# Spreading the mLSTM's window rows by DMAs from a DRAM scratch instead of by TensorE

**Trace summary.** The page is one execution under the profiler, slowest core; times in us unless marked ns, Lnnn a source line. Parts: engine busy times, 40 slices in busy tenths (PEclk is TensorE's granted clock), DMA queues, the critical chain, the costliest instruction groups (busy, mean ns, idle before and its releaser), DMA issues. The chain is left out here.

```text
span 875.0 us, 14990 instructions; the slowest of 8 cores (867.3 to 875.0 us)
## 1 busy us (share of the span) xinstructions
PE 845.4 (97%) x6320; PEld 800.3 (91%) x6320; DVE 420.6 (48%) x719; ACT 288.3 (33%) x471; POOL 15.7 (2%) x34
## 2 busy tenths in 40 slices
PE   4999899999999999999999899999999999999997
PEld 2788889989999899998999899999999998999996
DVE  5979671145511555116441477664235312365554
ACT  5574333223422144121432234032203424232223
POOL 0000000000000000000002000000000000000000
PEclk9999999999999999999999899999999999999999
DMA  9510132001310013100122965127787571899980
GB/s 242 175 49 1 49 115 79 1 1 50 145 49 2 1 49 145 50 1 1 49 97 65 303 217 197 49 97 249 253 290 255 187 269 63 273 335 343 333 304 25
DMA packets 19753, 119.37 MB, mean 136 GB/s; under 512 B 3652, under 2 KB 4164, under 8 KB 6248
## 3 DMA queue, kind: packets, MB, share of 16 engines
q1 hardware_dynamic: 18312, 115.76, 38.4%
q0 software_dynamic: 944, 2.13, 0.7%
q10 hardware_dynamic: 432, 0.52, 0.2%
HBM read 117.87 MB, written 0.52 MB: 135 GB/s over the span
## 5 line engine op out<-in xcount | busy, mean ns | idle before, releaser
L493 PE MATMUL ps<-whi,zhi 128*128 128x256 f32 (+1 forms) x608 | 175.0, 288 | 2.6 <-issue 2.2
L493 PE MATMUL ps<-wlo,zhi 128*128 128x256 f32 (+1 forms) x608 | 172.8, 284 | 0.0
L493 PE MATMUL ps<-whi,zlo 128*128 128x256 f32 (+1 forms) x608 | 172.7, 284 | 0.0
L493 PEld LDWEIGHTS ps<-whi,zhi 128*128 128x128 f32 x608 | 117.4, 193 | 4.1 <-issue 2.7
L493 PEld LDWEIGHTS ps<-wlo,zhi 128*128 128x128 f32 x608 | 117.4, 193 | 0.6 <-issue 0.2
L493 PEld LDWEIGHTS ps<-whi,zlo 128*128 128x128 f32 x608 | 117.4, 193 | 0.0
L1332 DVE TENSOR_TENSOR wlo<-raw,whi 128x1024 fp32r<-128x1024 f32 x40 | 48.6, 1224 | 140.0 <-ACT whi L903 139.8
L493 PE MATMUL ps<-zw,raw 128*128 128x130 f32 (+1 forms) x832 | 96.3, 275 | 0.0
L493 PEld LDWEIGHTS ps<-zw,raw 128*128 128x128 f32 x832 | 94.8, 191 | 0.3
L493 PE MATMUL ps<-zhi,whi 128*128 128x512 f32 x208 | 81.2, 397 | 11.6 <-ACT whi L903 11.6
L493 PE MATMUL ps<-zlo,whi 128*128 128x512 f32 x208 | 81.0, 396 | 2.0 <-DVE zlo L1418 2.0
(11 more groups left out here) (366 smaller groups left out, 1290.1 us busy)
## 6 DMA issues: line engine op xcount, KB each, us to landing
raw<-in_w_UA SPq DMA_DIRECT2D x11, 1024.0 KB, 9.7
rawd<-in_w_DN SPq DMA_DIRECT2D x11, 1024.0 KB, 8.3
raw<-in_w_MG SPq DMA_DIRECT2D x6, 1024.0 KB, 4.9
raw<-in_w_UG SPq DMA_DIRECT2D x6, 1024.0 KB, 9.1
raw_late<-in_w_UG SPq DMA_DIRECT2D x5, 1024.0 KB, 9.9
xall<-in_x_all SPq DMA_DIRECT2D x8, 512.5 KB, 14.2
raw<-in_w_K SPq DMA_DIRECT2D x4, 1024.0 KB, 6.3
raw<-in_w_B SPq DMA_DIRECT2D x4, 1024.0 KB, 8.3
```

The lines of the kernel that those rows point to most:

```text
L493: return pe.matmul(o, l, r, start=start, stop=stop)
```

**Old kernel.**

| what | before |
|---|---|
| median of the runs | 876.0 us |
| the profiled execution's own time | 877.16 us |
| its span, slowest core (core 6) | 875.0 us |
| the other cores' spans | 867.3 to 874.4 us |
| PE busy, share of the span | 97% |
| DVE busy | 48% |
| ACT busy | 33% |
| POOL busy | 2% |
| DMA, mean over the span | 136 GB/s |

**Computes.**

```python
bcum = jnp.cumsum(fc, axis=-1)
log_d = jnp.where(causal, bcum[..., :, None] - bcum[..., None, :] + ic[..., None, :], -jnp.inf)
m_inter = bcum + m_st[..., None]
m_t = jnp.maximum(m_inter, jnp.max(log_d, axis=-1))
dmat = jnp.exp(log_d - m_t[..., None])
sc = jnp.einsum('bhtd,bhsd->bhts', qc, kc) * dmat
w_inter = jnp.exp(m_inter - m_t)
num = jnp.einsum('bhts,bhsv->bhtv', sc, vc) + w_inter[..., None] * jnp.einsum('bhtk,bhkv->bhtv', qc, c_st)
den = jnp.sum(sc, axis=-1) + w_inter * jnp.einsum('bhtk,bhk->bht', qc, n_st)
hc = num / jnp.maximum(jnp.abs(den), jnp.exp(-m_t))[..., None]
```

**Change tried.** The list `STEPS` loses its six `mb` steps, and the constant `row_select` is no longer loaded. Instead, POOL writes the rows to a DRAM scratch in six small DMAs, during the first stage, and reads them back in the second stage with three DMAs whose source repeats the eight rows on each of the 128 partitions: to `E` after `Q` 1, to `qw` after level 1, and to `em` after level 3. DVE and ACT do their parts of the rows as an extra behind the steps `O` 1, `O` 2 and level 6 (`ROW_WORK`).

```diff
-          ("mc",), ("O", 1), ("mb", 0, 0), ("hL", 3), ("O", 2), ("mb", 0, 1), ("hL", 4), ("O", 3), ("mb", 2, 0), ("mb", 2, 1), ("hL", 5),
-          ("HG", 0), ("hL", 6), ("mb", 1, 0), ("mb", 1, 1), ("mSA",), ("HG", 1), ("hXA",), ("hXB",), ("hT",), ("hx",), ("mN", 0), ("mN", 1),
+          ("mc",), ("O", 1), ("hL", 3), ("O", 2), ("hL", 4), ("O", 3), ("hL", 5), ("HG", 0), ("hL", 6), ("mSA",), ("HG", 1), ("hXA",), ("hXB",), ("hT",), ("hx",), ("mN", 0), ("mN", 1),
...
+ROW_WORK = {("O", 1): [(0, 0)], ("O", 2): [(0, 1)], ("hL", 6): [(1, 0), (1, 1)]}
...
+        row_dram = nc.dram_tensor("window_rows", (2 * ML_HEADS, 3, WIN + 1), F32, kind="Internal").ap()
...
-                    for t, src in ((sel, A["row_select"]), (lmask[:], A["level_mask"]), (cmask[:, :, 1:], A["causal_mask"][:, 0, :, 0:WIN - 1])):
+                    for t, src in ((lmask[:], A["level_mask"]), (cmask[:, :, 1:], A["causal_mask"][:, 0, :, 0:WIN - 1])):
...
-                if kind == "mb":
-
-                    pe.wait_ge(late_ld, 48)
-                    pe.wait_ge(w_wm, 1)
-                    w = WIN + (j == 1)
-                    for h in range(ML_HEADS):
-                        ins = mm(two(n, 2 * w)[:, h // 2, h % 2 * w:(h % 2 + 1) * w], sel[:, a[1], h], rowr[:, j, 0:w], True, True)
-                    return ins
...
-                elif kind == "mb" and j == 2:
-                    done(n)
-                    A_(em[:, a[1]].rearrange("p (b h) t -> p b (h t)", b=2), two(n, 2 * WIN), ACT.Copy).then_inc(em_done, 1)
-                    release(n, em_done, a[1] + 1)
...
+                if j == 1:
+
+                    pool.wait_ge(w_wm, 2)
+                    for d in range(2):
+                        for i, w in enumerate((WIN, WIN + 1, WIN)):
+                            pool.dma_start(row_dram[d * ML_HEADS:(d + 1) * ML_HEADS, i, 0:w], rowr[BWD * d:BWD * d + ML_HEADS, i, 0:w]).then_inc(rows_out, 16)
...
+            spread = lambda i, w: bass.AP(row_dram.tensor, i * (WIN + 1), [[0, P], [3 * (WIN + 1), 2 * ML_HEADS], [1, w]])
+            pool.wait_ge(rows_out, 96)
...
+            pool.wait_ge(pe_done, AT[("Q", 1)] + 1)
+            pool.dma_start(E[:].rearrange("p d h t -> p (d h) t"), spread(0, WIN)).then_inc(e_in, 16)
             pool.wait_ge(pe_done, AT[("hL", 1)] + 1)
+            pool.dma_start(view(qw, 0, [2 * WIN, 2 * ML_HEADS], [1, WIN + 1]), spread(1, WIN + 1)).then_inc(qw_in, 16)
+            pool.wait_ge(pe_done, AT[("hL", 3)] + 1)
+            pool.dma_start(em[:].rearrange("p d h t -> p (d h) t"), spread(2, WIN)).then_inc(em_done, 16)
             pool.dma_start(xw[:], A["x_win"]).then_inc(xw_ld, 16)
...
+                        dve.wait_ge(c_col, 1)
+                        dve.wait_ge(e_in, 16)
+                        line(TT(E[:, d], E[:, d], bc(ccol[:, BWD * d:BWD * d + ML_HEADS].rearrange("p (h o) -> p h o", o=1), [P, ML_HEADS, WIN]), ALU.add))
+                        dve.wait_ge(late_ld, 32)
+                        line(TT(E[:, d], E[:, d], view(cmask, d * WIN, [0, ML_HEADS], [1, WIN]), ALU.min))
+                        dve.sem_inc(e_arg, 1)
+                        return
                     dve.wait_ge(qk_ready, 8)
...
+                    dve.wait_ge(qw_in, 16)
+                    even, odd = [view(qw, (d * KT + i) * WIN, [2 * WIN, ML_HEADS], [1, WIN]) for i in range(2)]
+                    q_even, q_odd = [view(qT, i * WIN, [2 * WIN, ML_HEADS], [1, WIN]) for i in range(2)]
+                    line(dve.tensor_copy(eh[:, d], view(qw, d * KT * WIN + WIN, [2 * WIN, ML_HEADS])))
+                    line(TT(odd, q_odd, even, ALU.mult))
+                    line(TT(even, q_even, even, ALU.mult))
```

More of the change, by code:

```diff
@@ L317, in build @@
                 Xf = sb("Xf", [P, 2, HG_HEADS, WIN], F32, c1)
-                xf0 = Xf[:]
-                sel = bass.AP(xf0.tensor, 0, [[xf0.ap[0][0], ROWS], [ML_HEADS * P, 2], [P, ML_HEADS], [1, P]])
                 Xx = sb("Xx", [P, 2, HG_HEADS, 2], F32, c1)
@@ L406, in build @@
                              "p_done", "m_h", "m_sq")]
+        rows_out, e_in, qw_in = [sem(n) for n in ("rows_out", "e_in", "qw_in")]
         y_m, y_h, mem_sq, mem_z, mem_hi, mem_lo, kx_done, vx_done, mg_done, x2_done, nsq, nrs, u_done = [
@@ L991, in window_rows @@
                 act.wait_ge(w_rows, 1)
-                A_(rowr[:, 1], rowr[:, 1], ACT.Exp)
+                A_(rowr[:, 1], rowr[:, 1], ACT.Exp).then_inc(w_wm, 1)
                 A_(rowr[:, 2, 0:WIN], rowr[:, 2, 0:WIN], ACT.Exp).then_inc(w_wm, 1)
@@ L1236, in step @@
                     act.wait_ge(fin_st, 32)
+                for row, d in ROW_WORK.get((kind, *a), []):
+                    if row == 0:
+                        act.wait_ge(e_arg, d + 1)
+                        A_(E[:, d], E[:, d], ACT.Exp).then_inc(e_exp, 1)
                 for h in FREED_BY.get((kind, *a), []) if kind != "KX" else ():
@@ L1735, in step @@
                         TT(yh[:], yh[:], rs2[:], ALU.mult).then_inc(y_h, 1)
-                elif kind == "mb" and j == 0:
+                elif kind == "mb":
                     d = a[1]
[L1739 to L1755, removed]
-                    dve.wait_ge(qk_ready, 8)
[L1757 to L1763, removed]
@@ new lines, in step @@
+                    if j == 0:
+                        dve.wait_ge(c_col, 1)
+                        dve.wait_ge(e_in, 16)
+                        line(TT(E[:, d], E[:, d], bc(ccol[:, BWD * d:BWD * d + ML_HEADS].rearrange("p (h o) -> p h o", o=1), [P, ML_HEADS, WIN]), ALU.add))
+                        dve.wait_ge(late_ld, 32)
+                        line(TT(E[:, d], E[:, d], view(cmask, d * WIN, [0, ML_HEADS], [1, WIN]), ALU.min))
+                        dve.sem_inc(e_arg, 1)
+                        return
@@ L1786, in step @@
                     done(n)
-                    dve.wait_ge(em_done, 2)
+                    dve.wait_ge(em_done, 16)
                     src = two(n, 3 * WIN).rearrange("p d (i t) -> p d i t", i=3)
@@ L1901, in step @@
                         STT(y[:, c], pair_of(n)[:, c], fin[:, 0:1], gfin[:, c], ALU.mult, ALU.mult).then_inc(y_done, 1)
+                for row, d in ROW_WORK.get((kind, *a), []):
+                    step(n, "mb", row, d)
                 for h in FREED_BY.get((kind, *a), []):
```

1 line of the change is left out of this document (removed).

**Predicted.** PE was taken as the bound, with DVE arriving together with it in the last stage: 4.15 (tree) + 0.6 (`HQ` 3 load) - 0.1 (row products) = 4.65 us, so 871.4 us against the median 876.0; range 868.6 to 876.8.

**Effect.** Change in run time: -0.77%.

The changed kernel ran in 868.28 and 869.24 us, against 876.0, 875.91 and 874.77 us of the kernel before: a ratio of 0.9923, 95% interval 0.9899 to 0.9947, about 6.7 us less. The forecast was 871.4 us, 0.5% less, with a range from 868.6 to 876.8.

The account below looks back on a forecast made before the run.

Parts of the forecast that it names:

- rival 1: Ahead of `mN` 0: PE keeps all 6.14 us, if DVE's row products become 2 us shorter; 869.3 us, chance 0.07.
- What leaves PE ahead of hXA: The `mb` steps leaving PE's stream: 6.14 us together, 4.15 ahead of level 6, counted whole, and 1.99 behind it.
- the cadence: PE in the tree: one level and one panel take 5.56 us, PE and not DVE setting the pace.
- The new wait for DVE: PE waits 2.1 us for DVE's row products ahead of `mN` 0, so the 1.99 us there count as nothing.
- Rival 2: Behind the one-column products: PE's new rest makes the low-clock stretch last as long again, 1.7 us more, 873.1 us; chance 0.14.
- the sign of being wrong that it named: PE's granted clock below full for clearly longer than before, where three windows of 2 us lost 1.7 us.
- row_select: SP's queue ahead of `HQ` 3's panel: one load less shortens PE's wait for its weights by 0.6 us, between 0 and 0.82.
- The reads: POOL's three reads take 9 us each, bounds 5.6 to 25.5, and cost nothing; `E` has 21.5 us of cover.
- within 10 us: Sign of being right: `E`'s read lands within 10 us.
- Rival 3: All partitions reading the same bytes are served slowly, 24.7 us a read; `em` late, up to 887 us; chance 0.12.
- The writes: POOL's six writes in the first stage, ahead of head 1's halo copies, cost nothing, 24 us ahead of the first read.
- Rivals 1 and 4: The latter: DVE holds levels 3 to 5, so the time stays at 875 to 876 us; chance 0.05.

Follow-up runs that it names:

- row1_only: The kernel before with only row 1 spread by a DMA read (`mb` 1 off PE; `mb` 0, `mb` 2, `row_select` stay): 1.0009 of the kernel before.
- rows_early: The changed kernel with DVE's row products of row 1 moved into its waits behind `O` 3 and level 5: 0.9945 of the kernel before; on another chip 892.46 against 901.31 us.
- one_go: The changed kernel with its three reads issued together behind `Q` 1: median 891.85 us against 901.31 of the kernel before on that chip.
- e_late: The changed kernel with `E`'s read issued behind `O` 0 and `qw`'s behind `Q` 1 in its place: 1.0007 of the kernel before.
- sel_back: The changed kernel with `row_select` loaded again ahead of `HQ` 3's panel, though nothing reads it: median 917.84 us against 922.66 of the kernel before.
- after_again: The changed kernel as it stands, run beside the kernel before on a third chip: 0.9874 of the kernel before.

**Why the prediction came out as it did.**

The path held in the main: the tree gained, and the steps behind `hXA` gave row 1's time back. The time was met less well than the range suggests. 868.28 and 869.24 us lie below the forecast's own 871.0 to 872.5, where rival 1 had put the time (869.3), and rival 1's mechanism did not come about. In the account above the change is worth 0.66 + 6.93 - 2.26 = 5.33 us against 4.65: the tree gave 0.79 more, `HQ` 3 0.06 more, and the stretch behind `hXA` gave back 0.17 more. The 1.03 us that come ahead of the change are chance.

**What leaves PE ahead of hXA: 6.14 us forecast, 6.93 measured.** The mechanism held: no idle time between levels, DVE 1.7 us ahead (forecast 1.9). The step that was mis-sized is the cadence, 5.36 us instead of 5.56. The forecast took it from a level and a panel of the kernel before, next to an `mb` step. Without that neighbour the level takes 1.95 us instead of 2.05, and the score products 1.96 instead of 2.06. So the price of an `mb` step from its start to the next start left out what it cost the matmuls around it, some 0.8 us in all. The one 36-row product that stays in the changed kernel (`ident,rowc`, 511.73) has such neighbours too: level 2 ahead of it takes 511.73 - 509.86 = 1.87 us to the next start and `O` 1 behind it 3.68, where level 3 takes 1.79 and `O` 2 3.57. That the 36-row weights do this is argued from these rows; no run separated it.

**The new wait for DVE: 2.1 us forecast, 1.80 + 0.28 = 2.08 measured.** The row products took 3.63 us (forecast 3.6). The rest stands two steps ahead of where the sum had it: `hT` waits for the pair of `mSA`, `hx` for that of `HG` 1. `mN` 0 waits for nothing and starts 0.52 us behind the end of DVE's copy (545.70), not 0.11; PE's small steps in between, at the lower clock, are what it follows. As DVE does all this in order, the size came out the same. `row1_only` shows that row 1 is worth nothing by itself on its chip, `rows_early` that the rest is DVE's products in order: moved, it is gone.

**Rival 2, a longer low clock behind the rest: in part.** Four windows of 2 us lie below full instead of three, a loss of 3.4 us by the forecast's way of counting instead of 1.7; so the sign of being wrong that it named did show. But PE does little in the first, where it rests. From `hXA` to `ho` 0 the cores take 2.26 us more, 0.4 beyond their mean rest of 1.86, not 1.7. The Trainium skill (TensorE: Matmul & The Clock Gate, Part 1) has activity release the throttled state; the sign agrees (0.59, 0.50, 0.50 and 0.70 behind the rest), and the measurement sets the size.

**row_select: 0.6 us forecast, about 1.6 measured over the profiles.** The wait gave 0.72. The step stopped at the wait: `HQ` 3's work behind it mostly runs at the lower clock, and without the load it took 0.86 us less. In the result's own two profiles the two are smaller, 0.21 and 0.45; that their sum meets the forecast's 0.6 is luck, as the wait alone was meant.

**The reads: 9 us forecast, 12.4 to 13.7 measured on core 2,** inside 5.6 to 25.5; "within 10 us" missed on every core for `E`. It cost nothing, as the cover was long enough: `E` came at 494.02 + 12.4 = 506.4, 8.8 us ahead of its use. Rival 3 (21 us and more, and a slower kernel) did not come about; the 24.3 us of `one_go` show that the third of three reads in one go is that slow. From the Trainium skill's 22.5 GB/s for a port (SBUF — State Buffer, A bandwidth-pool intuition that's wrong) the estimate was 23.6 us a read if one port served them; at 12.4 us the measurement differs, and it decides. `e_late` shows the other half: a landing of 12.2 us with 18 us less cover made DVE wait, and nothing was left of a gain on the kernel before.

**The writes: nothing forecast.** POOL issued the six at 182.73 in 2.98 us and they landed in 1.5. They wait for the rows, and head 1's first halo copy, behind them, starts at 184.9 us instead of 170.7 (means of the cores); the next copies keep their distance of 1.03 us to the kernel before, so nothing was held up. Rivals 1 and 4 are out: the rest is there, and so is the gain.

**What to carry to other kernels.**

A step that leaves the bounding engine is worth its time, plus what its neighbours then save (0.8 us beside 6.14 here, the cause argued), less what the engine behind it then keeps waiting; look for idle slots of that engine ahead of the wait, as `rows_early` did. Price a load by the wait it causes and by the low clock behind that wait. Ask at which clock the rest of the stretch then runs: on two chips here the tree ran at a lower clock in the kernels that had fewer steps in it, and much of the gain went with that. Spread reads issued one by one, each where its cover begins, made nobody wait, though a weight panel took up to twice as long to land; in one go they made PE wait for that panel, 0.87 to 2.00 us on four of six cores, and one of them 18 us later made DVE wait, 5.03 to 8.71 us.

**What was not expected of the hardware.**

- Behind a wait of 2 to 4 us at `HQ` 3 the same 32 matmuls took 5.2 to 6.6 us on nine cores of the result's two profiles, and 3.65 on the other two.
- Where the chip's clock was low, the 32 one-column products took 4.45 us on average (`sel_back`) instead of 3.63 to 4.62 in the result, the rest behind them was 0.60 us, and filling it gained 0.56 us.
- The three reads of 1024 rows each, with the six writes, added only 624 packets (1.62 MB) to POOL's queue, not 3072, so the packet-for-packet upper bound of 25.5 us had no ground.
- The tree took 19% more time (53.88 against 45.26 us) on two cores of `after_again`, at a granted clock of 0.81, while the six others ran it at full clock in the same execution.
